# Expert products of a routed layer: from 64-column tiles and cut operands to 32-column tiles of uncut float

## The edit

The slots become 384, in three row tiles of 128, each of four column tiles of 32. Eight of the twelve column tiles belong to fixed ranks (4, 2, 1, 1), and four are given out on the chip to groups with more tokens; VectorE works out which (`places`, `owners`). All expert products are uncut float. A quad has 24 products: 3 row tiles, 2 blocks of 128 rows, 4 column tiles beside each other in the array. Tiles of a fixed rank read the piece where it landed, three tiles read one of the four pieces by a register, and for the fourth of the tiles that are given out VectorE copies a piece once a quad. Tokens and hidden values are not cut either. The weights land in a ring of five quads, and all four pieces of a quad are left together.

```diff
-TILE = 64
-ORDER = (0, 1, 2, 3)
-GATE, UP = (4, 5, 2, 3), (6, 7, 0, 1)
+TILE = 32
+SLOTS = 384
+FIXED = (4, 2, 1, 1)
+BY_REGISTER, BY_COPY = (0, 1, 2), 3
+OWNER = ((("dynamic", 0), 0, 0, 0), (("dynamic", 1), 0, 1, 1), (("dynamic", 2), "copy", 2, 3))
+NUMBER = (8, 0, 1, 2, 9, 3, 4, 5, 10, 11, 6, 7)
+QUADS = (6, 10, 14, 18, 0)
+COPIES = (4, 5)
+GATE, UP, FREE = (4, 5, 2), (6, 7, 0), (3, 1)
...
             if p.place is not None:
-                s, halves = order[small // 2 % len(order)], (small % 2,)
+                n, r = divmod(small, 4)
                 small += 1
...
+                cell = QUADS[n % len(QUADS)] + r
+                self.places.append((cell, f"quad{n % len(QUADS)}", 4 * (n // len(QUADS) + 1), hold([key(cell)], j, False)))
+                self.slots.append((COPIES[n % 2], hold([key(COPIES[n % 2])], j, True)) if r == 3 else (0, []))
+                continue
...
-            chain(o[:, :], [(x[:, i, k * 128:k * 128 + 128], M.P[:, i, :])
+            chain(o[:, 0:SLOTS], [(x[:, i, k * 128:k * 128 + 128], M.P[:, i, :])
                                 for x in (H2T.hi, H2T.lo) for i in range(2)]).then_inc(*up("gx", k))
...
+    def owned(pieces, owner, k):
...
+        i = pieces[3].n
+        four = M.quad_of(K, i)
+        if owner == "copy":
+            return M.copy_of(K, i)[:, k, :]
+        if isinstance(owner, int):
+            return four[:, owner, k, :]
         if not K.final:
...
+            return four[:, 0, k, :]
+        return four[:, bass.ds(dynamic[owner[1]], 1), k, :].rearrange("p r n -> p (r n)")
...
     def quad(w, e, k0, c0, X, ready, banks, start, stop, label, hook=None):
...
-        def full(h, r):
-            ready(r)
-            P.wait_ge(*at("lo_w", h.n))
+        pieces = [take(D[w][e::4], k0, 2, c0, 512, True, r) for r in range(4)]
+        for t in range(3):
+            ready(t)
+            if t == 2:
+                P.wait_ge(*at("lo_w", pieces[3].n))
             for k in range(2):
-                last = mm3(bank[banks[r]][:, :], (X[r].hi[:, k0 + k, :], X[r].lo[:, k0 + k, :]),
-                           (h.hi[:, k, :], h.lo[:, k, :]), start and k == 0, stop and k == 1)
-            return last
-
-        def beside(left, right, r):
-            ready(r)
-            o = bank[banks[r]]
-            for k in range(2):
-                mm(o[0:TILE, :], X[r][:, k0 + k, 0:TILE], left(k), start and k == 0, stop and k == 1)
-                last = mm(o[TILE:128, :], X[r][:, k0 + k, TILE:128], right.raw[:, k, :], start and k == 0, stop and k == 1)
-            return last
...
+                for j in range(4):
+                    x = slice(TILE * j, TILE * j + TILE)
+                    last = mm(bank[banks[t]][x, :], X[t][:, k0 + k, x], owned(pieces, OWNER[t][j], k), start and k == 0,
+                              stop and k == 1)
+            if stop and t < 2:
+                last.then_inc(*up(*label, t))
+        leave(pieces[3], last, *((*label, 2) if stop else ()))
+        for h in pieces[:3]:
+            K.used[h.n] = K.used[pieces[3].n]
+        if hook:
+            hook()
...
-    P.wait_ge(*at("idx"))
+    P.wait_ge(*at("dyn"))
     if K.final:
-        shared[0] = pe.value_load(M.IDX[0:1, 4:5], min_val=0, max_val=1)
+        dynamic += [pe.value_load(M.IDX[0:1, 4 + d:5 + d], min_val=0, max_val=3) for d in BY_REGISTER]
...
+            if p.place == 3:
+                copy_dynamic(i)
...
+    def copy_dynamic(i):
...
+        w(*K.landed(i))
+        for before in K.before_split(i):
+            w(*before)
+        four = M.quad_of(K, i)
...
+            src = four[:, bass.ds(dynamic[0], 1), :, :].rearrange("p r k n -> p (r k) n")
+        v.tensor_copy(M.copy_of(K, i), src).then_inc(*up("lo_w", i))
...
-    def gathered(k):
-        w(*at("XGh", k))
-        v.tensor_tensor(M.XG.lo[:, k, :], M.XW[:, k, 0:256], M.XG.hi[:, k, :].bitcast(F32),
-                        ALU.subtract).then_inc(*up("XGl", k))
...
-        w(*at("fg", k))
-        a.activation(M.XG.hi[:, k, :], M.XW[:, k, 0:256], ACT.Copy).then_inc(*up("XGh", k))
```

More of the change, by code:

```diff
@@ L131, with slot_constants @@
 CONSTS, CAT, DFT, AMASK, POSEMB = shape_constants()
+def slot_constants():
+    number = [TILE * n + j for n in NUMBER for j in range(TILE)]
+    starts = [TILE * sum(FIXED[:r]) for r in range(4)]
+    left = [TILE * (sum(FIXED) - sum(FIXED[:r + 1])) for r in range(4)]
+    half = [TILE * FIXED[r] - (TILE - 1) / 2 for r in range(4)]
+    return np.array(number + [0, 1, 2, 3] + starts + left + half, np.float32)
+SLOT_CONSTANTS = slot_constants()
 def wide(ap, n):
@@ L187, in lay, with key @@
         first = next((j for j, p in enumerate(self.stream) if p.place is not None), len(self.stream))
-        order = list(range(RAW_FIRST, RAW)) + [(first + j) % RAW_FIRST for j in range(RAW_FIRST)] + [RAW, RAW + 1]
+        order, later = (0, 1, 3, 4, 2), (2, 0, 1)
         self.places, self.slots = [], []
         count, holder = {}, {}
-        small = large = n_small = n_large = 0
+        small = large = n_large = 0
+        def key(cell):
+            return ("land", cell) if cell < 2 * RAW else ("cut", cell - 2 * RAW)
         def hold(cells, j, split):
             before = sorted({holder[c] for c in cells if c in holder})
-            holder.update({c: (j, split or p.raw or p.kept) for c in cells})
+            holder.update({c: (j, split or p.raw) for c in cells})
             return before
@@ L199, in lay @@
             if p.place is not None:
-                s, halves = order[small // 2 % len(order)], (small % 2,)
+                n, r = divmod(small, 4)
                 small += 1
[L202 to L205, removed]
+                cell = QUADS[n % len(QUADS)] + r
+                self.places.append((cell, f"quad{n % len(QUADS)}", 4 * (n // len(QUADS) + 1), hold([key(cell)], j, False)))
+                self.slots.append((COPIES[n % 2], hold([key(COPIES[n % 2])], j, True)) if r == 3 else (0, []))
+                continue
+            s = j % RAW_FIRST if j < first else order[large % RAW]
+            large += j >= first
+            name = f"raw{s}"
             count[name] = count.get(name, 0) + 1
-            cells = [("land", s, h) if s < RAW else ("cut", 8 + 2 * (s - RAW) + h) for h in halves]
-            self.places.append((s, halves[0], name, count[name], hold(cells, j, False)))
+            self.places.append((2 * s, name, count[name], hold([key(2 * s), key(2 * s + 1)], j, False)))
             if p.raw:
@@ L211, in lay @@
                 continue
[L212 to L217, removed]
+            cell = 4 * (n_large % WS if j < first else later[(n_large - before_experts) % WS])
+            n_large += 1
             if j < first:
                 before_experts = n_large
-            self.slots.append((cell, hold([("cut", cell + k) for k in range(size)], j, True)))
+            self.slots.append((cell, hold([("cut", cell + k) for k in range(4)], j, True)))
     def place(self, i):
         self.lay()
-        return self.places[i][:2]
+        return self.places[i][0]
     def landed(self, i):
         self.lay()
-        _, _, name, n, _ = self.places[i]
+        _, name, n, _ = self.places[i]
         return self.sem(name), 16 * n
@@ L320, in raw_of, with quad_of, copy_of @@
     def raw_of(self, book, i, n):
-        s, half = book.place(i)
-        return self.land[s][:, half * PIECE // 2:half * PIECE // 2 + n]
+        cell = book.place(i)
+        if book.stream[i].place is None:
+            return self.raw[cell // 2][:, 0:n]
+        return self.ring[:, PIECE // 2 * cell:PIECE // 2 * cell + n]
+    def quad_of(self, book, i):
+        o = PIECE // 2 * (book.place(i) - 3)
+        return self.ring[:, o:o + 2 * PIECE].rearrange("p (r k n) -> p r k n", r=4, k=2)
+    def copy_of(self, book, i):
+        o = PIECE // 2 * book.slot(i)
+        return self.ring[:, o:o + PIECE // 2].rearrange("p (k n) -> p k n", k=2)
     def cut_of(self, book, i, n):
         o = PIECE // 2 * book.slot(i)
-        size = PIECE if i >= len(book.stream) or book.stream[i].place is None else PIECE // 2
-        return self.cut[:, o:o + n], self.cut[:, o + size:o + size + n]
+        return self.cut[:, o:o + n], self.cut[:, o + PIECE:o + PIECE + n]
     def f(self, o, n, split=None):
@@ L436, in lay_out @@
         split = lambda o, k: self.halves(o, 512, k)
-        self.SG = [f(512 * r, 512) for r in range(4)]
-        self.XW, self.XG = f(8136, 4096, 8), self.halves(12232, 2048, 8)
+        self.SG = [f(512 * r, 512) for r in range(3)]
+        self.XW = f(8136, 8 * SLOTS, 8)
         self.H2T = self.halves(16328, 2048, 2)
[L440 to L446, removed]
+        self.P = self.pairs[:, 20424:20424 + 2 * SLOTS].rearrange("p (i n) -> p i n", i=2)
+        self.IOTA = f(23240, len(SLOT_CONSTANTS))
+        self.HD = [[f(o + 512 * r, 512, 4) for r in range(3)] for o in (21192, 16328, 2048, 8136)]
```

(140 more changed lines are left out.)

78 lines of the change are left out of this document (27 added, 51 removed).

## The program it belongs to

```python
D_MODEL, D_EXPERT, N_EXPERTS, N_GROUPS, EXPERTS_PER_GROUP, TOP_K = 1024, 512, 16, 4, 4, 2

def grouped_moe(h, router_w, router_b, w_gate, w_up, w_down):
    ...
    scores = jax.nn.sigmoid((ht @ router_w).astype(f32))
    sel = scores + router_b.astype(f32)
    group_score = lax.top_k(sel.reshape(-1, N_GROUPS, EXPERTS_PER_GROUP), TOP_K)[0].sum(-1)
    group = jnp.argmax(group_score, axis=-1)
    in_group = (jnp.arange(N_EXPERTS) // EXPERTS_PER_GROUP)[None, :] == group[:, None]
    _, idx = lax.top_k(jnp.where(in_group, sel, -jnp.inf), TOP_K)
    w = jnp.take_along_axis(scores, idx, axis=-1)
    w = w / jnp.sum(w, axis=-1, keepdims=True)
    gates = jnp.sum(jax.nn.one_hot(idx, N_EXPERTS, dtype=f32) * w[..., None], axis=1).astype(h.dtype)
    out = jnp.zeros_like(ht)
    for e in range(N_EXPERTS):
        hid = jax.nn.silu(ht @ w_gate[e]) * (ht @ w_up[e])
        out = out + gates[:, e:e + 1] * (hid @ w_down[e])
    return out.reshape(shape)
```

## Where the time went without the edit

| what | before |
|---|---|
| median of 3 runs | 1645.32 us (1642.95 to 1645.53) |
| span of the profiled execution | 1647.1 us |
| TensorE products busy | 1571.2 us (95%) |
| VectorE busy | 971.4 us (59%) |
| ScalarE busy | 738.7 us (45%) |
| DMA, whole span | 297.64 MB, mean 181 GB/s |
| chain that ended last | PE 84%, DVE 9%, ACT 5% |

### Its profile

One profiled execution on the slowest core, in us unless ns is written; L12 is line 12 of the kernel. 1 busy time (PEld: TensorE's weight loads), 2 busy tenths in 40 slices (PEclk: granted clock), 3 DMA queues, 4 the chain that ended last, 5 costly groups with the idle time before them and its releaser, 6 DMA issues.

```text
span 1647.1 us, 22158 instructions
## 1 busy us (share of the span) xinstructions
PE 1571.2 (95%) x9226; PEld 1237.7 (75%) x9226; DVE 971.4 (59%) x1318; ACT 738.7 (45%) x971; POOL 9.1 (1%) x19
## 2 busy tenths in 40 slices
PE   7999999999999999999999889999999998899997
PEld 3688868899986555555568666999977966899986
DVE  4668465355665445455456476656666666755655
ACT  5555434534434433333443454544444354444433
POOL 0000000000000000000000000000000000000000
PEclk9899999999999999999999999999999998999999
DMA  7636303225755888989874223555535513455440
GB/s 244 238 103 208 112 26 105 97 84 177 248 184 175 317 318 316 332 307 316 310 263 159 77 103 102 182 177 186 182 143 174 173 63 130 168 189 179 173 160 26
DMA packets 142074, 297.64 MB, mean 181 GB/s; under 512 B 6711, under 2 KB 18280, under 8 KB 141016
## 3 DMA queue, kind: packets, MB, share of 16 engines
q1 hardware_dynamic: 140064, 287.94, 50.2%
q0 software_dynamic: 1152, 5.72, 1.0%
q10 hardware_dynamic: 760, 2.58, 0.4%
HBM read 295.16 MB, written 1.05 MB: 180 GB/s over the span
## 4 chain that ended last, share of the span: by engine, by line
PE 84%; DVE 9%; ACT 5%; issue 1%; DMA 1%; ACTq 0%; DVEq 0%
PE bank L500 82%; DVE cut L1595 3%; PE bank L513 2%; ACT cut L2600 2%; DVE stat L1836 1%; ACT arena L2796 1%; DVE stat L2427 0%; DVE XT L2447 0%; DVE XT L2441 0%; DVE XT L2424 0%; DMA arena<-in_hy 0%; DMA raw<-in_w_in 0%; ACT arena L2929 0%; ACT arena L2805 0%; ACT pairs L2606 0%
## 5 line engine op out<-in xcount | busy, mean ns | idle before, releaser
L1595 DVE TENSOR_TENSOR cut<-raw,cut 128x2048 fp32r<-128x2048 f32 (+2 forms) x234 | 454.0, 1953 | 339.3 <-ACT cut L2600 338.8
L500 PE MATMUL bank<-pairs,cut 128*128 128x256 f32 (+1 forms) x4712 | 590.4, 285 | 11.7 <-DVE pairs L1620 3.3
L500 PEld LDWEIGHTS bank<-pairs,cut 128*128 128x128 f32 (+1 forms) x4712 | 578.3, 190 | 22.4 <-issue 19.5
L2600 ACT ACTIVATE cut<-raw 128x2048 fp32r<-128x2048 f32 (+2 forms) x234 | 380.2, 1639 | 257.4 <-PE bank L500 235.6
L500 PE MATMUL bank<-cut,pairs 128*128 128x512 f32 (+1 forms) x1980 | 475.8, 397 | 16.5 <-DVE cut L1595 13.2
L500 PEld LDWEIGHTS bank<-cut,pairs 128*128 128x128 f32 x1980 | 365.4, 190 | 126.7 <-DVE cut L1595 23.6
L500 PE MATMUL bank<-arena 128*128 128x128 f32 (+10 forms) x748 | 177.0, 393 | 17.4 <-ACT arena L2633 6.2
L500 PEld LDWEIGHTS bank<-arena 128*128 128x128 f32 (+4 forms) x748 | 106.6, 188 | 66.5 <-issue 45.4
L500 PE MATMUL bank<-raw,arena 128*64 128x512 f32 (+1 forms) x560 | 138.4, 596 | 1.1 <-DVE arena L2195 1.1
L500 PEld LDWEIGHTS bank<-raw,arena 128*64 128x64 f32 x560 | 42.2, 137 | 76.2 <-issue 74.7
L500 PE MATMUL bank<-landed,arena 128*64 128x512 f32 (+1 forms) x208 | 60.0, 596 | 0.0
(11 more groups left out here) (298 smaller groups left out, 992.5 us busy)
## 6 DMA issues: line engine op xcount, KB each, us to landing
raw<-in_w_in SPq DMA_DIRECT2D x30, 1024.0 KB, 5.2
raw<-in_w_mod SPq DMA_DIRECT2D x24, 1024.0 KB, 5.1
raw<-in_moe_w_down SPq DMA_DIRECT2D x48, 512.0 KB, 6.5
raw<-in_moe_w_gate SPq DMA_DIRECT2D x46, 512.0 KB, 5.9
raw<-in_moe_w_up SPq DMA_DIRECT2D x46, 512.0 KB, 5.9
raw<-in_ffn_w_gate SPq DMA_DIRECT2D x22, 1024.0 KB, 5.0
raw<-in_ffn_w_up SPq DMA_DIRECT2D x22, 1024.0 KB, 5.0
raw<-in_ffn_w_down SPq DMA_DIRECT2D x22, 1024.0 KB, 5.1
```

What stands on the lines that cost most here:

```text
L500: return pe.matmul(o, l, r, start=start, stop=stop, skip_group_check=True)
L1595: v.tensor_tensor(lo, M.raw_of(K, i, n), hi.bitcast(F32), ALU.subtract).then_inc(*up("lo_w", i))
L2600: a.activation(M.cut_of(K, i, n)[0], M.raw_of(K, i, n), ACT.Copy).then_inc(*up("hi_w", i))
```

## Expected

The prediction took TensorE (272 us) and the weight loads (270 us) as close limits of the expert stage, expected 278 us of its 324 us, a gain of 46 us, and so forecast 1600 us, between 1588 and 1622 us.

## Timing with the edit

Change in run time: -3.7%.

The changed kernel takes 1585.33 us (median of 4 runs, 1582.13 to 1590.31) against 1645.42 us for the kernel before in the same comparison. The ratio is 0.9625, with a 95% interval of 0.9595 to 0.9655, so 60.1 us are gone. The execution whose trace is read spans 1588.5 us; before it was 1647.1 us.

The account below looks back on a forecast made before the run.

Parts of the forecast that it names:

- The sum, 278 us for the stage: Expert stage, first expert product to next layer: 278 us expected of some 324, a gain of 46 us.
- TensorE's term: Expert stage, TensorE alone: 48 quads of 5.4 us plus 13 us of transposes and others, 272 us.
- the added 6 us: Expert stage: 6 us put on top of TensorE's 272 us because the TensorE and DMA limits lie close.
- The loads' term: Expert stage, weight loads alone: 280 us for 100.7 MB, less about 10 us landing before the first product, 270 us.
- The low end of the range: Whole kernel: the fastest time the prediction allowed, 1588 us.
- The limit of the loads: Expert weight loads: 320 GB/s at a share of 0.89 means 360 GB/s at full, 280 us or 5.8 us a quad.
- A shorter gather and longer ranking cancel: Gather and ranking: a shorter gather may save 2 us, and longer ranking gives it back.
- TensorE paced the stage before: Expert stage before the change: TensorE, busy throughout, sets the pace at 6.47 us a quad, with DMA close behind.
- VectorE and ScalarE not in the way: Expert stage: both lose the cut of two pieces, gain one copy a quad, and are far from full.
- The strongest way to a slower kernel: Expert products of 32 columns overlap only two at a time: 10.6 us a quad, about 1,830 us; chance of slower 0.07.

## Looking back

### Why the prediction was right in its direction and too small in its size

The main cause of the 60 us: TensorE's work on a quad of expert weights (one piece of 256 x 512 for an expert of each of the four groups; there are 48 quads) fell from 6.47 to 5.22 us, because 24 uncut products of 32 columns run in four column tiles at once. Over 48 quads that is 60 us (48 x 1.25), and the expert stage in the trace, from its first product to the next layer's first, shrank by 59 us. When the same 24 products were put on only two of the four column tiles, the quad took 10.4 us and the kernel 1825.1 us.

**The sum, 278 us for the stage: the step that failed.** The prediction put TensorE alone at 272 us and the loads alone at 270 us, and added 6 us because the two limits lay close together. The stage took 265.7 us, 12 us fewer, and all three terms were too long. With half the bytes loaded from the sixth quad on, the changed kernel's stage took 263.8 us; that is TensorE alone, 8 us under the 272. With half the products left out, so that TensorE waited for weights, the experts took 260.4 us from the first product to the last; that is the loads alone, 10 us under the 270. With both at work the stage took 1.9 us more than TensorE alone, where 6 us had been added. So 8 of the 12 us are TensorE's term and 4 the added 6 us. The loads' term alone put right would have left at least 272 us, a time of 1593 us.

Neither limit by itself is worth anything clear of the noise: with half the bytes the changed kernel took 1582.69 us (ratio to the kernel before 0.961, 0.9592 to 0.9629), with half the products 1583.68 us (0.9621, 0.9594 to 0.9647), against 1585.33 us (0.9625, 0.9595 to 0.9655) with all bytes and products. The low end of the range, 1588 us, leaves a stage of 267 us; the prediction does not say what it rests on, and it lay 3 us above the time.

**TensorE's term, four products side by side at 5.3 to 5.5 us a quad: right in kind, 0.18 us too long.** The 272 us were 48 quads of 5.4 us and 13 us for transposes and others. Measured were 5.22 us a quad, 24 products at 0.87 us and four at a time, and 13.2 us for the rest: the quad was mis-sized, by 8.6 us over 48. The lower figure, 5.3 us, came from uncut products of before, two side by side, 16 of them in 7.09 us; that counts in the end of the last record. From their start to that of the next products it is 7.02 us, which would have given 5.27 us a quad. The second figure, 5.5 us, came from the spacing of 0.115 us between loads and products with 128 columns, and did not hold for 32 columns: the quad has 48 records of products in 5.22 us, 0.109 us apart, in bunches of four. The Trainium skill says in "TensorEngine Tiling (Array Packing)", Key Properties, that different tiles can load weights and multiply in parallel; the trace agrees, with four weight loads of 0.11 us each lying within 0.13 us, every 0.43 us.

**The limit of the loads, 360 GB/s or 280 us: wrong.** The prediction divided 320 GB/s by a DMA share of 0.89 and took a share of 1 for the ceiling. The share is not so scaled: the queue ran flat at 387 GB/s with a share of 1.05, so 100.7 MB need 260 us, 20 us fewer. The prediction's own rows had a stretch at a share of 1.04 and 389 GB/s, and it should have taken that as what a full queue delivers. The Trainium skill's "Perfetto Trace Analysis", in its note that HBM use above 100% is normal for a single core, gives 358 GB/s as the share of a core whose neighbour is active too and says that a core alone can pull more. The 387 GB/s here, in a program on one core, lie above that share.

**A shorter gather and longer ranking cancel: not so.** With the granted clock at 1.00 as before, the gather started at 522.6 us before and after, so the ranking cost nothing that shows, and the first expert product came 2.4 us earlier (529.15 us, in the run with the two inner loops exchanged, against 531.56 us). The trace of the changed kernel itself shows 531.36 us, because a lower clock, 0.97 from 300 to 350 us, had delayed it before anything that changed. These 2.4 us and the 12 us of the stage are about the 15 us between the predicted 1600 us and the time.

**TensorE paced the stage before: right.** The prediction read this from a TensorE that was busy throughout and a load queue that waited for it. With half the bytes loaded, the kernel before kept its time (ratio 0.9997, 0.998 to 1.0013). With a third of its cut products left out it became faster (ratio 0.9755, 0.9729 to 0.9781), through the old buffers.

**VectorE and ScalarE not in the way: right.** One copy a quad costs VectorE 694 ns; in the 40 us from 560 us VectorE was busy for 7.53 us and ScalarE for 2.99 us.

**The strongest way to a slower kernel, two tiles at a time at 1830 us: it did not happen, and its price came out right with some luck.** It took 10.6 us a quad and left out the 13 us of other work, with which it would have been 1843 us. The run that forced it took 10.4 us a quad and 1825.1 us.

**The ring of five quads** was not charged with a gain. With three quads the ratio to the kernel before was 0.9629 (0.9611 to 0.9647), with five 0.9625 (0.9595 to 0.9655), so the times do not separate them. In the traces, one of each, the stage took 271.4 us with three and 265.7 us with five; whether that is the ring's doing stays open.

### What to carry to other kernels

Where an engine paces a stage, what a cheaper form of its work is worth is bounded by the next limit; take that limit from the fullest stretch that the trace has (here 389 GB/s in 13 us) and not from a mean rate divided by a busy share. Price products from rows of their own kind, from start to start, and do not add time for two limits that lie close unless a row shows it: here their meeting cost 1.9 us. Uncut float in four column tiles of 32 can beat three products of cut operands, if the rows can be sorted so that each tile needs its own weights and few tiles stay empty. When two limits meet, as here, halving either changes almost nothing, and the next gain needs both.

### What the runs showed of the hardware

The order of the products within a quad did not matter: with both products of one column tile next to each other the kernel took 1584.04 us (one run), where 1780 to 1950 us were expected if each waits for the one before it. TensorE did not start them in the order of the program: of the first eight records of a row tile two belonged to the first column tile, where the program has four of its records first. How far ahead the engine reaches was not tried.

Loads of 512 KB from one queue ran at 384 to 391 GB/s in every fortieth of the stretch from 540 to 780 us, with a DMA share of 1.05.

The granted clock fell when TensorE waited for weights: with half the products the stretch from 600 to 650 us shows 34.02 us busy of 50 and a mean of 0.86 of full speed, that is part of it at the lower of its two levels, 1.2 and 2.4 GHz. In the changed kernel, busy throughout, the same stretch shows 1.00.
